# Stick-breaking's new keys stored in 4-byte pieces from their feature-by-token layout, with regrouped fill matmuls and reordered feed-forward steps

**Trace summary.** How to read it: one execution, slowest core, us unless ns; L and a number is a source line. 1 busy time by engine, 2 the same in 40 slices (tenths; PEclk the granted TensorE clock), 3 DMA queues, 4 the chain that set the end, 5 groups by cost and what they waited for, 6 DMA issues and landing times.

```text
span 1502.1 us, 28766 instructions
## 1 busy us (share of the span) xinstructions
PE 1471.8 (98%) x10248; PEld 1370.4 (91%) x10248; DVE 937.4 (62%) x1507; ACT 702.1 (47%) x1576; POOL 590.0 (39%) x411
## 2 busy tenths in 40 slices
PE   8999999999999999999999999999999999999998
PEld 8999999989999898998788999999999999887776
DVE  7574463673746658745548665656555566688778
ACT  7354354564655647634435333333333333553544
POOL 2201101102010121243131888877788872455222
PEclk9999999999999999999999999999999999999999
DMA  6212112102121221344322233332333315943353
GB/s 192 67 58 65 53 46 73 53 30 71 62 62 52 68 58 52 133 158 171 124 85 84 71 106 105 105 93 79 101 105 105 105 54 185 376 126 93 92 165 130
DMA packets 158369, 150.70 MB, mean 100 GB/s; under 512 B 16488, under 2 KB 127632, under 8 KB 158288
## 3 DMA queue, kind: packets, MB, share of 16 engines
q1 hardware_dynamic: 151376, 140.96, 29.9%
q10 hardware_dynamic: 6912, 8.65, 1.6%
HBM read 107.60 MB, written 41.99 MB: 100 GB/s over the span
## 4 chain that ended last, share of the span: by engine, by line
PE 83%; DVE 6%; ACT 5%; issue 2%; POOL 2%; DMA 0%; ACTq 0%; DVEq 0%; SPq 0%; POOLq 0%
PE m_ya L2278 14%; PE m_yb L2278 13%; PE b_gm L1076 9%; PE m_ya L2303 5%; PE b_gm L1130 5%; PE a_gm L520 4%; PE a_gm L566 4%; PE m_yb L2303 4%; PE o_tb L2303 3%; PE m_ya L2345 3%; PE m_yb L2345 3%; PE m_ya L2336 3%; PE m_yb L2336 3%; PE b_ob L1202 2%; PE b_tb L1116 2%
## 5 line engine op out<-in xcount | busy, mean ns | idle before, releaser
L933 POOL TENSOR_TENSOR w_lo<-w_raw,w_hi 128x1024 fp32r<-128x1024 f32 x19 | 46.2, 2439 | 274.3 <-ACT w_hi L961 274.3
L1955 ACT ACTIVATE w_hi<-w_raw 128x512 fp32r<-128x512 f32 x88 | 55.5, 632 | 197.1 <-POOL w_raw L1846 197.1
L2278 PE MATMUL m_ya<-f_xc,w_hi 128*128 128x264 f32 x704 | 141.9, 284 | 5.0 <-DVE f_temps L2575 2.6
L2278 PE MATMUL m_yb<-f_xc,w_hi 128*128 128x264 f32 x704 | 143.7, 286 | 0.3 <-DVE f_xc L2452 0.3
L1851 POOL TENSOR_TENSOR w_lo<-w_raw,w_hi 128x512 fp32r<-128x512 f32 x88 | 124.1, 1420 | 38.9 <-ACT w_hi L1955 33.6
L2278 PEld LDWEIGHTS m_ya<-f_xc,w_hi 128*128 128x128 f32 x704 | 114.6, 188 | 5.6 <-issue 2.8
L2278 PEld LDWEIGHTS m_yb<-f_xc,w_hi 128*128 128x128 f32 x704 | 115.9, 190 | 0.6 <-DVE f_xc L2452 0.6
L1263 DVE TENSOR_TENSOR_SCAN b_fail<-b_fail 128x128 f32<-128x128 f32 (+8 forms) x72 | 93.2, 1294 | 32.2 <-ACT b_fail L989 31.8
L2303 PE MATMUL m_ya<-x_hi 128*128 128x512 f32 x396 | 108.1, 394 | 0.7 <-DVE x_hi L2649 0.7
L1939 POOL TENSOR_TENSOR x_whole<-f_wd_rest 128x512 f32<-128x512 f32 x43 | 66.6, 1551 | 104.5 <-DVE x_hi L2649 104.5
L337 POOL TENSOR_TENSOR w_lo<-w_raw,w_hi 128x1024 fp32r<-128x1024 f32 x15 | 36.8, 2459 | 171.2 <-ACT w_hi L373 171.2
(11 more groups left out here) (334 smaller groups left out, 4673.1 us busy)
## 6 DMA issues: line engine op xcount, KB each, us to landing
f_raw<-act_scratch SPq DMA_DIRECT2D x77, 256.0 KB, 2.8
w_raw<-in_w_in_dram SPq DMA_DIRECT2D x32, 512.0 KB, 3.9
f_raw<-in_w_gate_up_dram SPq DMA_DIRECT2D x22, 512.0 KB, 4.9
f_raw_odd<-in_w_gate_up_dram SPq DMA_DIRECT2D x22, 512.0 KB, 4.5
act_scratch<-x_whole SPq DMA_DIRECT2D x44, 256.0 KB, 2.9
m_gate<-gate_scratch SPq DMA_DIRECT2D x16, 528.0 KB, 4.3
act_scratch<-x_whole SPq DMA_DIRECT2D x11, 768.0 KB, 3.8
f_wd_rest<-in_w_down_dram SPq DMA_DIRECT2D x7, 1024.0 KB, 7.7
```

The costliest lines, as they stand in the source:

```text
L2278: last = pe.matmul(BANK[m][c][:, 0:CH], w_slot(m, w)[:, k, :], left(m, x, k, c), start=(m < 3 and k == 0 and n == 0), stop=(k == 3 and n = ...
```

**Starting point.**

- median of 3 runs: 1505.23 us (1503.53 to 1506.92)
- the profiled execution: its time, its span: 1503.91 us, 1502.1 us
- TensorE matmul (PE): 1471.8 us busy, 98% of the span
- TensorE weight load (PEld): 1370.4 us, 91%
- VectorE (DVE): 937.4 us, 62%
- ScalarE (ACT): 702.1 us, 47%
- GpSimd (POOL): 590.0 us, 39%
- transfers: 158,369 packets, 150.70 MB, 100 GB/s
- granted TensorE clock: 0.997 of full speed

**Computes.**

```python
def sb_attend(q, k, v, q_pos0):
    z = jnp.einsum('bqhd,bkhd->bhqk', q, k).astype(jnp.float32) * SCALE
    nq, nk = q.shape[1], k.shape[1]
    vis = jnp.arange(nk)[None, :] < (q_pos0 + jnp.arange(nq))[:, None]
    log_fail = jnp.where(vis, jax.nn.log_sigmoid(-z), 0.0)
    log_w = z + lax.cumsum(log_fail, axis=3, reverse=True)
    w = jnp.exp(jnp.where(vis, log_w, NEG))
    out = jnp.einsum('bhqk,bkhd->bqhd', w.astype(v.dtype), v)
    return out.reshape(q.shape[0], nq, W_B)
...
        qa, ka, va, qb, kb, vb, ga, gb = mixer_inputs(rms_norm(xp, norm_mix_pre[l]), w_in[l])
        oa = swa_prompt(qa, ka, va, attn_sink[l], rel_bias)
        ob = sb_prompt(qb, kb, vb)
        mix = merge(oa, ob, ga, gb, w_branch_a[l], w_branch_b[l], w_out[l])
        xp = xp + rms_norm(mix, norm_mix_post[l])
        xp = xp + rms_norm(swiglu(rms_norm(xp, norm_ffn_pre[l]), w_gate_up[l], w_down[l]), norm_ffn_post[l])
...
        sb_kp.append(kb)      # (DEPTH, BATCH, SEQ, H_B, HEAD_DIM)
        sb_vp.append(vb)
```

**Modification.** New keys are copied from PSUM to `kout` as features x tokens and stored from there, with the output addressed feature by token, so each piece that is written is one float32 number of 4 bytes at a step of 2,048 bytes. The key transposes, `ktok` and its copies go. The wait for the previous pair's stores moves from ahead of the `ktok` copies to ahead of the `kout` copies, and values are stored first. Beside that, branch A's fill matmuls are divided differently over its blocks (their total stays), and the feed-forward part takes some roundings, copies and activations in another order.

```diff
--- before.py
+++ after.py
@@ -227,8 +227,9 @@
             GATE_MM = GATES * MM
 
 
-            AHEAD, BETWEEN, FILL = 12, 8, (17, 6, 3)
-            FILLED = AHEAD + 3 * BETWEEN
+            AHEAD, BETWEEN = 12, 8
+            FILL = [(17, 6, 3)] * 2 + [(15, 5, 2), (17, 8, 5)] * 3 + [(15, 5, 2), (17, 6, 3)]
+            FILLED = [AHEAD + 3 * BETWEEN + sum(sum(n) for n in FILL[:i]) for i in range(NT + 1)]
             W = w_in[0].rearrange("(k p) n -> p k n", p=P)
 
             def done_at(g, j, c):
@@ -464,7 +465,7 @@
                         if i in (5, 7):
                             hi(g, {5: NU - 1, 7: NU}[i])
 
-                        while sent < GATES and MM * (sent + 1) <= FILLED + sum(FILL) * i:
+                        while sent < GATES and MM * (sent + 1) <= FILLED[i]:
                             gate_chunk(g, sent)
                             sent += 1
                         if i >= 1:
@@ -604,8 +605,8 @@
                                         pe.matmul(out, lhs, hi[:, ks], start=True, stop=False)
                                         last = pe.matmul(out, lhs, lo[:, ks], start=False, stop=True)
                                 last.then_inc(z_done, 1)
-                        first = FILLED + sum(FILL) * i
-                        gates(g, first, FILL[0])
+                        first = FILLED[i]
+                        gates(g, first, FILL[i][0])
                         if i >= 1:
                             for t in range(2):
                                 s, q = 2 * (i - 1) + t, ROWS[i - 1]
@@ -619,7 +620,7 @@
                                         last = pe.transpose(tb[s % 2][0:w, (2 * n + a) * P:(2 * n + a) * P + q],
                                                             pr[0:q, s % NB, a, col:col + w], ident[0:q, 0:q])
                                 last.then_inc(turned, 1)
-                        gates(g, first + FILL[0], FILL[1] + FILL[2])
+                        gates(g, first + FILL[i][0], FILL[i][1] + FILL[i][2])
                         if together(i):
                             pe.wait_ge(o_out, past(g * NT + together(i)[0]))
                         for f in together(i):
@@ -791,7 +792,7 @@
             kh = sb(ctx, "b_kh", [P, 2, TOKENS], F32R)
             kl = sb(ctx, "b_kl", [P, 2, TOKENS], F32R)
             kvt = sb(ctx, "b_kvt", [P, TOKENS])
-            ktok = sb(ctx, "b_ktok", [P, NT, P])
+            kout = sb(ctx, "b_kout", [P, TOKENS])
             vtok = sb(ctx, "b_vtok", [P, NT, P])
             CB = PAST // P
             kc = sb(ctx, "b_kc", [P, 2, CB, P])
@@ -835,7 +836,7 @@
             KEYS = [(i + 1) * P for i in range(NBLK)] + [PAST + DEC]
             PIECES = [1 if n <= 512 else 2 for n in KEYS]
             NZ = 2 * sum(PIECES)
-            NTOK = 8
+            NTOK = 5
             GROUPS = [-(-n // 512) for n in KEYS]
             NW = 2 * sum(GROUPS)
             NG = NTOK + NW
@@ -880,11 +881,13 @@
                 def store(p):
                     sp.wait_ge(turned_out, past(p * NTOK + NTOK))
                     sp.sem_inc(passed, 1)
-                    for dst, dst_s, src in ((sb_k_prompt, sb_k_sample, ktok), (sb_v_prompt, sb_v_sample, vtok)):
-                        sp.dma_start(dst[0, 0].rearrange("(b t) h d -> t b (h d)", t=P)[:, :, bass.ds(p * P, P)],
-                                     src[:, 0:NBLK, :]).then_inc(kv_stored, 16)
-                        sp.dma_start(dst_s[0, 0].rearrange("t h d -> t (h d)")[:, bass.ds(p * P, P)],
-                                     src[0:DEC, NBLK, :]).then_inc(kv_stored, 16)
+                    sp.dma_start(sb_v_prompt[0, 0].rearrange("(b t) h d -> t b (h d)", t=P)[:, :, bass.ds(p * P, P)],
+                                 vtok[:, 0:NBLK, :]).then_inc(kv_stored, 16)
+                    sp.dma_start(sb_v_sample[0, 0].rearrange("t h d -> t (h d)")[:, bass.ds(p * P, P)],
+                                 vtok[0:DEC, NBLK, :]).then_inc(kv_stored, 16)
+                    for dst, at in ((sb_k_prompt, slice(0, SEQ)), (sb_k_sample, slice(SEQ, TOKENS))):
+                        sp.dma_start(dst[0, 0].rearrange("t h d -> (h d) t")[bass.ds(p * P, P), :], kout[:, at],
+                                     allow_slow_non_contiguous=True).then_inc(kv_stored, 16)
 
 
                 sp.wait_ge(*a_multiplied)
@@ -1070,8 +1073,6 @@
 
                 def gemm(p, j, c):
                     for k in range(KT):
-                        if j == 2 and c == 2 and k == 3:
-                            tok_group(p, 4, range(8, 9))
                         for n, (w, x) in enumerate(((w_hi, x_hi), (w_lo, x_hi), (w_hi, x_lo))):
                             last = pe.matmul(gm[c][:, 0:CW], w[:, SLOT[j], k, :], x[:, k, chunk(c)],
                                              start=(k == 0 and n == 0), stop=(k == KT - 1 and n == 2))
@@ -1157,10 +1158,6 @@
                     for c in range(NCH):
                         pe.wait_ge(stack_lo, past(p * (3 * NCH) + (NCH + c + 1)))
                         gemm(p, 2, c)
-                        if c == 1:
-                            pe.wait_ge(stack_lo, past(p * (3 * NCH) + 2 * NCH))
-                            tok_group(p, 2, range(4))
-                            tok_group(p, 3, range(4, 8))
 
                     for i in range(NT + 1):
                         if i < NT:
@@ -1176,10 +1173,10 @@
                         first += FILL[i][1]
                         if i == 0:
                             pe.wait_ge(stack_lo, past(p * (3 * NCH) + 3 * NCH))
-                            tok_group(p, 5, range(4))
-                            tok_group(p, 6, range(4, 8))
+                            tok_group(p, 2, range(4))
+                            tok_group(p, 3, range(4, 8))
                             gates(p, first, FILL[i][2])
-                            tok_group(p, 7, range(8, 9))
+                            tok_group(p, 4, range(8, 9))
                         else:
                             turn(p, i - 1, 1, 0)
                             gates(p, first, FILL[i][2])
@@ -1231,9 +1228,10 @@
                             last = dve.tensor_tensor(qs[HD:P, a, chunk(c)], gm[c][a * HD:(a + 1) * HD, 0:CW],
                                                      qs[0:HD, a, chunk(c)].bitcast(F32), ALU.subtract)
                         last.then_inc(stack_lo, 1)
+                    dve.wait_ge(kv_stored, past(p * 64))
                     for c in range(NCH):
                         dve.wait_ge(stack_hi, past(p * (2 * NCH) + (NCH + c + 1)))
-                        dve.tensor_copy(kvt[:, chunk(c)], gm[c][:, 0:CW])
+                        dve.tensor_copy(kout[:, chunk(c)], gm[c][:, 0:CW])
                         for a in range(2):
                             for half in range(2):
                                 rows = slice(half * HD, (half + 1) * HD)
@@ -1243,14 +1241,11 @@
                     for a in range(2):
                         dve.wait_ge(kc_hi, past(p * 2 + a + 1))
                         dve.tensor_tensor(kcl[:, a, :], tb[a][:, 0:PAST], kch[:, a, :].bitcast(F32), ALU.subtract).then_inc(turned_out, 1)
-                    dve.wait_ge(kv_stored, past(p * 64))
-                    for n, blocks in enumerate((range(4), range(4, 8), range(8, 9))):
-                        tok_out(p, 2 + n, ktok, blocks)
                     for c in range(NCH):
                         dve.wait_ge(gemm_done, past(p * CH + (2 * NCH + c + 1)))
                         dve.tensor_copy(kvt[:, chunk(c)], gm[c][:, 0:CW]).then_inc(stack_lo, 1)
                     for n, blocks in enumerate((range(4), range(4, 8), range(8, 9))):
-                        tok_out(p, 5 + n, vtok, blocks)
+                        tok_out(p, 2 + n, vtok, blocks)
 
                     for i in range(NT + 1):
                         if i < NT:
@@ -1493,7 +1488,7 @@
             def xsum(n, c):
                 return xspot(n, c) if n else x_sum_rows[:, xrow(0, 1, c), :].rearrange("p (k t) -> p k t", t=CH)
 
-            FIRST_ORDER = ((0, 0), (0, 1), (1, 0), (2, 0), (3, 0), (4, 0), (3, 1), (1, 1), (5, 0), (2, 1), (6, 0), (4, 1), (5, 1), (6, 1))
+            FIRST_ORDER = ((0, 0), (0, 1), (1, 0), (2, 0), (3, 0), (4, 0), (3, 1), (1, 1), (5, 0), (6, 0), (2, 1), (4, 1), (5, 1), (6, 1))
 
             def multiplied(u, m, c):
 
@@ -1521,8 +1516,8 @@
             def turn_bank(t, half):
                 return tb[half]
 
-            X_AT = ((1, 0), (0, 0), (2, 0), (1, 1), (3, 0), (0, 1), (4, 0), (2, 1), (3, 1), (4, 1))
-            ROUND_AT = ((1, 0), (0, 0), (2, 0), (4, 0), (1, 1), (3, 0), (0, 1), (2, 1), (3, 1), (4, 1))
+            X_AT = ((1, 0), (0, 0), (2, 0), (1, 1), (3, 0), (4, 0), (0, 1), (2, 1), (3, 1), (4, 1))
+            ROUND_AT = ((1, 0), (0, 0), (2, 0), (4, 0), (1, 1), (3, 0), (2, 1), (3, 1), (0, 1), (4, 1))
 
             def unit_at(it, e):
                 return not isinstance(it, int) or unit(it, e) > 0
@@ -1908,9 +1903,8 @@
                 pool.wait_ge(xn_ready, NT)
```

(46 more changed lines are left out.)

**After the run.** The kernel now needs 56.3% more time.

The change takes 2349.41 us (median; 2348.38 to 2359.01) against 1504.99 us before in the same comparison: ratio 1.563, 95% interval 1.559 to 1.566. It is 844 us slower.

What follows compares the result with a forecast made beforehand. It took TensorE to bound stick-breaking, with a 120 us key store stalling it: three stalls of 90 us plus 76 us, less 5.6 us gained, add 340 us, giving 1845 us (range 1495 to 2180).

Steps and rivals of the forecast that it cites:

- the chain of waits: Stick-breaking: a key store over about 30 us delays next query weights on its queue, stalling ScalarE, and TensorE with it.
- The transposes are on the path: Stick-breaking: TensorE bounds it, so dropping nine key transposes from each of four pairs saves about 4.6 us.
- The reordering of fill and feed-forward work gives 1 us: Moved fill matmuls and new feed-forward orders remove no work; they were given 1 us.
- The slack of 30 us: Stick-breaking: a key store over about 30 us stalls ScalarE at its cast of the next query weights.
- the wait that ends last: Last pair of stick-breaking: it waits for its stores only some 44 us after issue.
- The store's time: Key store on the transfer queue: estimated at 203 us, or 100 us with twofold overlap; the sum used 120 us.
- The sum: Whole kernel, for a store of 120 us: 3 x 90 + 76 - 5.6 = 340 us added.
- The overlap: Key store on the transfer engines: 100 us per store if small pieces overlap twofold, against 203 us.
- The 24 ns: Key store pieces: the line through two large queues leaves roughly 24 ns at no size, hence 203 us per store.

**Why the prediction was wrong.**

The direction and the chain of waits were right, the time of the key store was not: 1845 us was predicted, with 2180 us as the upper end, and 2349 us measured. The main cause of the loss is that the key store writes 131,072 pieces of 4 bytes per pair of heads to device memory at 27.8 ns per piece and transfer engine. It lands after 227.5 us where the 512 KB of values take 3.4 us, and while it drains, SyncE's next issue is held for 209 us, with the next pair's weights behind it. With the same bytes written as whole rows (feature by token, so not in the order of the output), and nothing else changed, the kernel took 1492.1 us.

- **The transposes are on the path: right.** 4.6 us were forecast for 36 transposes, from eight in 1.03 us. With the key store put back to transposes and 512-byte pieces the kernel took 1497.05 us, with whole rows 1492.12 us: 4.9 us.
- **The reordering of fill and feed-forward work gives 1 us: too small.** With only the store put back, the kernel was 7.1 us faster than before: 2.6 us by the start of the merge, from branch A's fill, and about 4.6 us from the feed-forward orders, as two profiled executions divide it.
- **The slack of 30 us, and the wait that ends last: right.** The prediction said that a store of more than 30 us stalls ScalarE at its cast of the next query weights, three times, and that the last pair waits for its stores 44 us after issue. Measured: the last transfer of a store lands after 240.4 us, and ScalarE waits 209.6 us, which is 31 us less. In the last pair that transfer took 256.8 us and the wait 206.8, so the slack there was 50 us and not 44.
- **The store's time: this is the step that failed.** A line through the two large queues (47 ns a packet at 931 bytes, 56 ns at 1,251 bytes) gave 24 ns for a packet of no size. That made 203 us for a store, or 100 us if small pieces overlap twofold. The sum took 120 us, and the upper end of 2180 us is about what it gives with the full 203. Measured: 227.5 us for the prompt's keys, 240.4 us for the last transfer. The overlap was about as guessed, with 1.86 packets at a time on each transfer engine in the gap. The 24 ns was not: the busy share of SyncE's queue grew by 86.9% of 16 x 2346.8 us less 29.9% of 16 x 1502.1 us, about 25,400 us over 536,448 more packets, or 47 ns for 4 bytes, as much as for 931 bytes before. The slope between two large sizes said nothing of small ones. With 240 us in the prediction's own sum (three stalls of the store less 30 us, one of the store less 44, and 5.6 us gained), 3 x 210 + 196 - 5.6 = 820 us, against 844 measured.
- **The rest of the 844 us.** The kernel with whole rows has the same 10,212 matmuls and a span that is 854.9 us shorter. Of these, TensorE was idle for 838.8 us, 834.4 of them in the four gaps, and busy for 16.1 us more, beside a lower granted clock (0.52 in a gap, 0.68 from 527 to 540 us). Against those stand the 12 us that the kernel with whole rows gains over the kernel before.
- **Why 27.8 ns.** Half as many pieces of 8 bytes, at twice the step, took 105.9 us, so with the same bytes the time followed the pieces. As many 4-byte pieces at a step of 8 bytes, in two transfers, landed after up to 586 us in device memory and after 82 us in an on-chip tile (10 ns a piece), so at that step most of the time belongs to the write to device memory. What in that write takes the time stays open. Where the pieces land matters, since at the 8-byte step they held SyncE for 563 us instead of 209, but whether the step, the neighbouring pieces or the split into two transfers did it was not run apart.
- **The queue is not all of it.** With all loads of stick-breaking moved to ScalarE's queue they landed in 16.2 us and the kernel took 2253 us: the stall moved to VectorE's wait for `kout` to be free. A store of 230 to 250 us does not fit into a pair of 91 us, whatever waits for it.

**What to carry to other kernels.**

Count the pieces of a transfer before its bytes: a store whose last dimension is strided writes one piece per element, and here 512 KB so written took 67 times as long as in 512-byte pieces. Work taken off the busiest engine (4.9 us here) is not to be paid with a transfer that no wait seems to need: look for what is issued behind it on the same queue, and for the buffer that its landing frees. Do not extrapolate a packet's time from large sizes to small ones; where no row has the size, the range has to reach beyond what the line gives. Here its upper end was the line's own 203 us per store.

**What the runs showed of the hardware.**

- 4-byte pieces written to device memory: 27.8 ns per piece and transfer engine at a step of 2,048 bytes. At a step of 8 bytes, in two transfers, the same count held the issuer 2.7 times as long (563 us against 209), where the same time or less was expected. Into an on-chip tile at that 8-byte step, also in two transfers, they landed in 82 us, 10 ns per piece.
- An issue on SyncE is held for most of the time in which the pieces of the transfer ahead land: the long transfer itself was issued in 1.13 us and landed in 227.5 us, and the small one after it took 209.19 us to issue. With 8-byte pieces, which landed in 105.9 us, the hold was 90 to 95 us.
- ScalarE's queue stays open meanwhile: 512 KB loads issued on it landed in 16.2 us (median) beside the running store, against about 4 us undisturbed.
